# FoX sample attention with the queries stationary: one head's products in four 32-column tiles, and key biases by a one-hot product

## The diff under test

The sample part of FoX is turned round.
- For one head, the 64 query columns are split in two groups `a` of 32 columns (four sequences each). The 32 query columns are the stationary operand, loaded into one of four 32-column tiles of the array, tile r for sequence 4a + r; that sequence's 256 cached keys move. The result has queries (of all four sequences; only those of sequence r in tile r are wanted) on partitions and keys along the row. The 64 new keys are added in the same way. Two banks, 4 + a, hold the two groups.
- The key bias comes first into the same banks: `batch_rows` (one-hot rows for head and sequence, float32r, written for each head by GpSimd) is stationary and `bias_s` (high and low part of all key biases, made once in turn 0) moves, 320 columns. The prompt gets its bias from `head_rows` and `bias_p`, which takes the place of the `ones` by `neg_c` products.
- The softmax of the sample runs on 128 partitions and two groups; the causal mask serves the new keys alone. Rows of tile r that belong to the other three sequences are computed and never read. Normalising moves behind the values.
- The probabilities are turned (six transposes), the own values are two products of 64 rows of contraction with 128 columns, and the cached values move in 32-column tiles: 16 products of 128 columns. The 2 x 128 x 128 result is normalised and turned to features (two transposes), and the wanted 8 columns of each sequence are copied out.
- Steps are earlier: sample softmax at step 0, values at step 4, the end at step 7 instead of 9. The loads of keys for the second head go from s = 28 to 30, those of values from 26 and 36 to 25 and 33.
- Turn 0 has a little more setup on PE (biases and masks, behind blocks of units 6 and 8).

```diff
-            def past_logit(q, r):
-                b, g = r // PAGES, r % PAGES
-                return pe.matmul(bank(5, g * SAMPLE + b * NT, NT), keys[:, r, :], q[:, SEQ + b * NT:SEQ + (b + 1) * NT],
-                                 start=True, stop=True)
-            def past_value(r):
-                b, g = r // PAGES, r % PAGES
-                return add(bank(3, SEQ + b * NT, NT), values[:, r, :], probs_st[:, g, b * NT:(b + 1) * NT], stop=g == 1)
...
+                if step == -1 and n == 0:
...
+                    pe.wait_ge(on["batch_rows_ready"], head + 1)
+                    for a in range(2):
+                        add(bank(4 + a, 0, T), batch_rows[:, a, :], bias_s, start=True)
+                if step == -1 and n == 1:
+                    pe.wait_ge(on["keys_landed"], 16 * NB * PAGES * (head + 1))
+                    for a in range(2):
+                        for r in range(4):
+                            b = 4 * a + r
+                            add(psum[32 * r:32 * r + 32, 4 + a, 0:2 * P], q[:, SEQ + 32 * a:SEQ + 32 * a + 32],
+                                keys[:, PAGES * b:PAGES * b + PAGES, :].rearrange("p g k -> p (g k)"))
+                        for r in range(4):
+                            last = add(psum[32 * r:32 * r + 32, 4 + a, 2 * P:2 * P + SAMPLE], q[:, SEQ + 32 * a:SEQ + 32 * a + 32],
+                                       k[:, SEQ:T], stop=r == 3)
+                    last.then_inc(on["fox_qk_done"], 1)
...
+                    if n == 3:
...
+                        of_head = head_rows[:, head:head + 1].to_broadcast([P, P])
+                        add(bank(6, 0, P), of_head, bias_p[:, 0:P], start=True)
+                        add(bank(6, 0, P), q[:, 0:P], k[:, 0:P], stop=True)
+                        add(bank(6, P, 2 * P), of_head, bias_p, start=True)
+                    if n == 4:
+                        add(bank(6, P, 2 * P), q[:, P:2 * P], k[:, 0:2 * P], stop=True).then_inc(on["fox_logits_done"], 1)
+                if step == 2 and n < 6:
...
+                    if n < 4:
+                        turn(bank(7, n * P, P), probs_s[:, n // 2, (n % 2) * P:(n % 2) * P + P], P)
+                    else:
+                        last = turn(bank(2, (n - 4) * P, P, SAMPLE), probs_s[:, n - 4, 2 * P:2 * P + SAMPLE], P)
...
+                if step == 4 and n == 0:
+                    pe.wait_ge(on["fox_probs_st_ready"], 2 * head + 2)
+                    for a in range(2):
+                        add(bank(4 + a, 0, DH), own_st[:, a, :], v_tok[0:SAMPLE, 2, :], start=True)
+                if step == 4 and n == 1:
+                    pe.wait_ge(on["values_landed"], 16 * NB * PAGES * (head + 1))
+                    for a in range(2):
+                        for g in range(PAGES):
+                            for r in range(4):
+                                last = add(psum[32 * r:32 * r + 32, 4 + a, 0:DH], probs_st[:, PAGES * a + g, 32 * r:32 * r + 32],
+                                           values[:, PAGES * (4 * a + r) + g, :], stop=g == 1 and r == 3)
...
+                if step == 6 and n < 2:
+                    if n == 0:
+                        pe.wait_ge(on["fox_o_s_ready"], head + 1)
+                    last = turn(bank(7, 160 * n, P), o_s[:, n, :], P)
```

More of the change, by code:

```diff
@@ L168, in hybrid_step @@
         v_tok = part(4096, 3, DH)
[L169 to L174, removed]
+        probs = part(4480, 3 * P)
+        probs_t = part(4864, 3, P)
+        probs_s = part(5248, 2, 5 * SAMPLE)
+        o_s = part(5248, 2, DH)
+        own_st = part(5504, 2, P, rows=SAMPLE)
+        probs_st = part(5888, 2 * PAGES, P)
+        bias_s = b_high[:, KT - 1, :]
+        bias_p = b_low[:, KT - 1, 0:SEQ]
         scan_fox = part(320, T, rows=FH)
@@ L179, in hybrid_step @@
         w_a2 = part(960, GH * DK, rows=RANK, start=32)
+        lf_past = part(1472, PAGES, NB * FH)
+        later = part(1600, P)
+        causal_t = part(1728, SAMPLE, rows=SAMPLE)
+        causal_four = part(0, 2, P, rows=SAMPLE)
+        minus_head = part(256, NB * FH)
+        c_four = part(1792, 2, P, rows=FH, start=64)
         square = part(0, T)
@@ L355, in _ @@
             pool.dma_start(lfT[:, :], lf_rows).then_inc(on["lf_stored"], 16)
+            pool.wait_ge(on["scan_ready"], 1)
+            for head in range(FH):
+                if head:
+                    pool.wait_ge(on["fox_qk_done"], head)
+                for at in (0, SAMPLE):
+                    rows = slice(at, at + SAMPLE)
+                    of_batches = ident[rows, rows].rearrange("p (a j h) -> p a j h", a=2, h=FH)[:, :, :, head:head + 1]
+                    link(pool.tensor_copy(batch_rows[rows, :, :].rearrange("p a (j x) -> p a j x", j=4),
+                                          of_batches.to_broadcast([SAMPLE, 2, 4, 32])))
+                pool.sem_inc(on["batch_rows_ready"], 1)
             pool.wait_ge(on["lf_stored"], 16)
@@ L1001, in first_turn @@
                     pe.wait_ge(on["c_rows_ready"], 1)
[L1002 to L1004 removed]
+                    for k in range(2):
+                        turn(bank(2, FH * k, FH), c_rows[:, k * P:(k + 1) * P], FH, 64)
+                    for a in range(2):
+                        last = turn(bank(2, FH * (2 + a), FH), c_four[:, a, :], FH, 64)
                     last.then_inc(on["c_turned"], 1)
+                if s == 6 and n == 2:
+                    pe.wait_ge(on["constants_ready"], 1)
+                    for a in range(2):
+                        last = turn(bank(5, SAMPLE * a, SAMPLE), causal_four[:, a, :], SAMPLE)
+                    last.then_inc(on["causal_turned"], 1)
+                    minus = minus_head[64:64 + FH, :]
+                    add(bank(6, 0, SAMPLE, SAMPLE), minus, c_rows[:, SEQ:T], start=True)
+                    add(bank(6, SAMPLE, SEQ, SAMPLE), minus, c_rows[:, 0:SEQ], stop=True).then_inc(on["bias_done"], 1)
                 if s == 8 and n == 2:
                     pe.wait_ge(on["lf_past_landed"], 16 * NB * PAGES)
[L1008 to L1011 removed]
+                    add(bank(7, 0, P, SAMPLE), lf_past[:, 0, :], later, start=True)
+                    add(bank(7, 0, P, SAMPLE), lf_past[:, 1, :], ones[:, :])
+                    add(bank(7, P, P, SAMPLE), lf_past[:, 1, :], later, stop=True).then_inc(on["bias_done"], 1)
             def gla(i, s, n):
```

248 lines of the change are left out of this document (113 added, 135 removed).

## The program it belongs to

```python
def fox_sample(q, k, v, lf, k_cache, v_cache, lf_cache, page_table):      # 8 sequences, 8 new tokens each, 8 heads
    c_past = jnp.cumsum(lf_past, axis=1)                                  # over 2 pages of 128 cached rows
    c_past = c_past - c_past[:, -1:, :]
    cq = jnp.cumsum(lf, axis=1).transpose(0, 2, 1)
    # for each of the 2 pages
    s = jnp.einsum('bthd,bphd->bhtp', q, kp) * scale + (cq[..., None] - cp[:, :, None, :])
    # ... running max, exp, sum, and acc += p @ vp; then the 8 new tokens among themselves, causal
    s = jnp.einsum('bthd,bshd->bhts', q, k) * scale + (cq[..., None] - cq[:, :, None, :])
    # ...
    return (acc / l[..., None]).transpose(0, 2, 1, 3)
```

## The kernel as it stood

| | |
|---|---|
| median of three runs | 1954.51 us |
| the profiled execution's own time | 1951.31 us |
| its span, first to last instruction | 1949.6 us |
| PE busy (weight loads: PEld) | 1924.8 us, 99% (1875.2 us, 96%) |
| DVE busy | 965.5 us, 50% |
| ACT busy | 678.2 us, 35% |
| DMA queue of loads and stores (q1), share of 16 engines | 46.3% |

### One profiled run, no edit

One profiled execution on the slowest core, in us unless ns is written; L12 is line 12 of the kernel. 1 busy time (PEld: TensorE's weight loads), 2 busy tenths in 40 slices (PEclk: granted clock), 3 DMA queues, 4 the chain that ended last, 5 costly groups with the idle time before them and its releaser, 6 DMA issues.

```text
span 1949.6 us, 31114 instructions
## 1 busy us (share of the span) xinstructions
PE 1924.8 (99%) x13005; PEld 1875.2 (96%) x13005; DVE 965.5 (50%) x1321; ACT 678.2 (35%) x904; POOL 7.2 (0%) x30
## 2 busy tenths in 40 slices
PE   8999999999999999999999999999999999999996
PEld 7999989998999899999999999999999999999996
DVE  7554445345444543566555444444444444444454
ACT  6332223222323223434443333333333333333343
POOL 1000000000000000000000000000000000000000
PEclk9999999999999999999999999999999999999998
DMA  6365426443644453445445444544455444544443
GB/s 230 111 183 165 152 95 211 135 161 113 196 130 152 140 175 125 152 168 180 150 138 159 146 135 150 170 152 151 125 161 160 150 144 134 175 142 150 136 145 109
DMA packets 129342, 295.26 MB, mean 151 GB/s; under 512 B 15770, under 2 KB 59298, under 8 KB 129202
## 3 DMA queue, kind: packets, MB, share of 16 engines
q1 hardware_dynamic: 121666, 284.54, 46.3%
q10 hardware_dynamic: 7504, 8.72, 1.3%
q0 software_dynamic: 32, 0.01, 0.0%
HBM read 283.25 MB, written 9.97 MB: 150 GB/s over the span
## 4 chain that ended last, share of the span: by engine, by line
PE 98%; DVE 1%; DMA 0%; ACT 0%; issue 0%; DVEq 0%; SPq 0%
PE banks L971 32%; PE banks L972 29%; PE banks L973 29%; PE banks L984 4%; PE banks L981 1%; PE banks L1073 1%; PE banks L1031 1%; PE banks L1063 1%; PE banks L1039 0%; DVE a_low L856 0%; DMA weights_raw<-in_w_project 0%; PE banks L1020 0%; DVE weights_low L583 0%; DVE gates L864 0%; DVE gates L958 0%; PE banks L997 0%
## 5 line engine op out<-in xcount | busy, mean ns | idle before, releaser
L583 DVE TENSOR_TENSOR weights_low<-weights_raw,weights_high 128x1024 fp32r<-128x1024 f32 (+2 forms) x530 | 605.9, 1144 | 605.0 <-ACT weights_high L379 602.2
L379 ACT ACTIVATE weights_high<-weights_raw 128x1024 fp32r<-128x1024 f32 (+2 forms) x530 | 524.3, 991 | 660.9 <-PE banks L973 656.2
L971 PE MATMUL banks<-a_high,weights_high 128*128 128x320 f32 x2224 | 731.2, 329 | 0.4 <-DVE weights_low L583 0.4
L972 PE MATMUL banks<-a_low,weights_high 128*128 128x320 f32 x2224 | 688.2, 309 | 0.0
L973 PE MATMUL banks<-a_high,weights_low 128*128 128x320 f32 x2224 | 687.7, 309 | 0.0
L971 PE MATMUL banks<-b_high,weights_high 128*128 128x320 f32 x1664 | 515.5, 310 | 0.1
L973 PE MATMUL banks<-b_high,weights_low 128*128 128x320 f32 x1664 | 514.8, 309 | 0.0
L972 PE MATMUL banks<-b_low,weights_high 128*128 128x320 f32 x1664 | 514.8, 309 | 0.0
L971 PEld LDWEIGHTS banks<-a_high,weights_high 128*128 128x128 f32 x2224 | 419.2, 188 | 21.9 <-issue 15.0
L972 PEld LDWEIGHTS banks<-a_low,weights_high 128*128 128x128 f32 x2224 | 419.4, 189 | 0.6
L973 PEld LDWEIGHTS banks<-a_high,weights_low 128*128 128x128 f32 x2224 | 417.7, 188 | 0.0
(11 more groups left out here) (195 smaller groups left out, 751.2 us busy)
## 6 DMA issues: line engine op xcount, KB each, us to landing
weights_raw<-in_w_gate_up SPq DMA_DIRECT2D x176, 512.0 KB, 3.5
weights_raw<-in_w_project SPq DMA_DIRECT2D x160, 512.0 KB, 3.5
weights_raw<-in_w_down_a SPq DMA_DIRECT2D x64, 384.0 KB, 3.1
weights_raw<-in_w_down_b SPq DMA_DIRECT2D x64, 320.0 KB, 2.9
weights_raw<-in_w_merge SPq DMA_DIRECT2D x32, 512.0 KB, 3.3
weights_raw<-in_w_out SPq DMA_DIRECT2D x32, 512.0 KB, 3.6
area<-in_cache_kT SPq DMA_DIRECT2D x128, 64.0 KB, 2.4
area<-in_cache_v SPq DMA_DIRECT2D x128, 64.0 KB, 2.4
```

What stands on the lines that cost most here:

```text
L379: act.activation(high[:, u % SLOTS, 0:n], raw[:, u % SLOTS, 0:n], ACT.Copy).then_inc(on["high_ready"], 1)
L583: dve.tensor_tensor(low[:, u % SLOTS, 0:n], raw[:, u % SLOTS, 0:n], high[:, u % SLOTS, 0:n].bitcast(F32), ALU.subtract).then_inc(on["low_r ...
L971: pe.matmul(bank(b, 0, T), w_high, x_high[:, k, :], start=first and n == 0, stop=False, skip_group_check=True)
L972: pe.matmul(bank(b, 0, T), w_high, x_low[:, k, :], start=False, stop=False, skip_group_check=True)
```

## Measured

Faster: a run takes 2.4% less time than it did.

The changed kernel takes **1906.85 us** (median of four runs, 1905.34 to 1908.32) against 1953.57 for the kernel before (four runs), a ratio of 0.976 with a 95% interval of 0.9745 to 0.9774. That is 46.7 us less. The time that rival 2 gave, four streams at once, was 1908 us.

A forecast was written before the change was run, and what follows sets the result against it. PE's own instruction stream was taken as the bound. A head would cost 9.85 us against 12.9, 24 us less for eight, with some 2 us of setup added: 1954.5 - 22 = 1932 us, range 1908 to 1956.

The forecast's parts named there:

- rival 2: In the column-tiled gaps: four tiles stream at once, a head costs 6.9 us, 46 us less, 1908 us; chance 0.14.
- The prices of everything on the whole array: Per head on PE, outside the column tiles: kept parts 1.95 us, new parts 2.25 us, priced from distances between starts.
- The setup in turn 0: Extra transposes and products on PE in turn 0, forecast to add some 2 us.
- Entering and leaving a column-tiled group: Logits and values gaps: 0.3 us for a group in 32-column tiles, bounds 0.17 and 0.40.
- The cover of the other engines: Units 20 to 30: other engines' slack hides their moved work; a failed cover would cost up to 3.5 us a head.
- PE starts its matmuls in program order: Tiled gaps: pass 2 waits for pass 1, then the next tile starts; each product costs one stream and one short load.
- The two terms that rested on it: Column-tiled gaps of a head under program order: logits 3.0 us, values 2.65 us.
- rival 1: Column-tiled gaps: no overlap between tiles, 12.5 us a head, logits 4.5 and values 3.8, 1953 us, no change; chance 0.12.
- Rival 3: Column-tiled gaps: no overlap and every 32-column load exposed, 14.4 us a head, slower at 1968 us; chance 0.10.
- the forecast's own range: Whole kernel: 1921 to 1936 us, from bounds on entering a tiled group, its loads and the one-hot products.

## Afterwards

### Why the prediction was wrong

**What held.** PE's stream was the bound and is the bound. The prices of everything on the whole array, with those read off neighbouring rows, were right to 0.02 us: the one-hots of the sample 0.293 (0.29), the prompt's two gaps 0.454 and 0.430 (together 0.88, for 0.24 + 0.63), six transposes 0.67 (0.66), own values 0.836 (0.84), three value products 0.66, two transposes at the end 0.22. The setup in turn 0 measured 1.8 us (2). Entering and leaving a column-tiled group is 0.34 us in both gaps (1.42 less a tile's streams of 4 x 0.216 + 4 x 0.055, and 1.21 less 8 x 0.109), for 0.3 with bounds of 0.17 and 0.40. The cover of the other engines held too: VectorE ends the sample's maxima at 304.97 in turn 1 and ScalarE its exponentials at 306.57, and PE wants them at 311.78.

**The step that failed** is "PE starts its matmuls in program order", from which followed that pass 2 waits for pass 1 and that only then the next tile can begin. The rows named for it show products on the whole array, where there is one place to run and order can't be told from a wait for that place; they didn't bear on four tiles. The two terms that rested on it were the whole miss: logits 3.0 for 1.42, values 2.65 for 1.21, together 3.0 us a head and 24 us of the 24.7 between the forecast gain and the measured one (22 and 46.7). What the runs showed in its place: a pass that waits for its tile doesn't hold up the passes behind it while its tile has room, for one that runs and three that wait. So the next tile begins 7 ns after the last one, not a stream of 0.21 us later. The two runs with eight and six passes in a row on a tile show starts out of program order directly.

**Rival 2** had the mechanism, in its words: "If PE keeps the passes of a product apart and fills the other tiles meanwhile". One assumption in its bound was off: I let loads of 32 columns, 0.03 us each, limit four streams. On one tile the second load of a gap does start 28 ns behind the first, but in the changed kernel the loads on different tiles start 7 ns apart, so loads run beside each other. The streams set the pace (0.109 a pass on each tile), and the values came out at 1.21 and not 1.3; the bound of 1.4 for the logits was that of the streams already, 4 x 0.21 + 4 x 0.055 + 0.3.

**Rivals 1 and 3.** One tile alone gave rival 1's gaps (4.66 and 3.81 for 4.5 and 3.8), and its time; with four tiles it didn't happen. Rival 3, every load exposed, is excluded by the same run: even on one tile the eight passes of 256 columns take 312.16 - 310.40 = 1.76 us, 0.22 each, and the stream alone is 0.21. The Trainium skill ("TensorE: Matmul & The Clock Gate", Part 3, The mechanism) says loads overlap running matmuls only in other row groups, though a paragraph ahead of that it also lets a load into the background buffer run ahead. Here all tiles use all rows and loads are hidden all the same, so the trace doesn't bear the row-group rule out for this form.

**On order** the Trainium skill ("TensorE: Matmul & The Clock Gate", Part 3, The mechanism) says that matmuls start and end in program order. The measurement differs for the starts: in the kernels with eight or six passes in a row, a pass of the next tile starts ahead of three older ones. Of the ends no run tells, since the trace models them. The 2.38 times for three column tiles that the Trainium skill gives ("TensorE: Matmul & The Clock Gate", Part 3, Measured speedup vs the span model) agrees in kind; here four tiles did the tiled gaps 4.66 / 1.42 = 3.3 and 3.81 / 1.21 = 3.1 times as fast as one. The Trainium skill doesn't name bfloat16 for this figure in that section, as the prediction did, and puts about 4 ns between tiles there, where the prediction worked out 28; measured were 7.

**The range.** Its low end was rival 2's time to the microsecond, with no spread of its own, though the 0.2% that I gave as the accuracy of a measurement is 4 us. The upper end of the forecast's own range is 2 us too high: the bounds named for it give 0.2 + 0.06 us a head, 1934 and not 1936. And 0.14 was too little for rival 2: the only row against it was about another case.

**The profiled execution** of the changed kernel shows 43.1 us less span than before, not 46.7. Most of the rest lies in turn 0. Windows of PE (stretch in us, length, busy, granted clock, DMA share, GB/s), after and then before:

```profile
35.00:40.00 5.00, 5.00 (x24) 1.00 0.67 203
40.00:47.00 7.00, 7.00 (x23) 0.51 0.26 85
47.00:52.00 5.00, 5.00 (x36) 1.00 0.32 100
```

```profile
40.00:47.00 7.00, 7.00 (x46) 1.00 0.42 131
```

From 40.15 to 46.98 us the granted clock is at its lower level, 1.2 GHz, and PE issues half as many matmuls. Units 4 to 8 take 4.85 us longer than before: units 4 and 5, where the fall lies, 3.06, and units 6 and 8, which hold the setup, 1.8. PE was busy throughout the 5 us ahead of the fall. Of the experiments' profiled executions two have the same stretch at the same place and five don't, so it doesn't belong to every execution; what sets it off no run here tells.

### What to carry to other kernels

Products that use 32 of the array's columns are worth offering to all four column tiles in turn, even if each is made of several passes: with up to four passes in a row on a tile the orders tried here took the same time (1906.85 and 1906.59 us), with six 16 us more and with eight 30. A trace in which an operation has only one place to run says nothing of how it is ordered when there are four; such a step wants its own rival with a real chance and a range that goes past it. And rows of zeros are cheap: a group of products in half the rows cost 0.34 to 0.39 us more here than the same group padded to 128.

### What the runs showed of the hardware

- Column tiles run side by side. In the changed kernel their first passes start 7 ns apart, and each tile then goes at its own stream's pace: 0.216 us for 256 float32 columns, 0.109 for 128, 0.055 for 64.
- What fits every order tried: each tile takes one running and three waiting passes; the program's order holds the others back only when the next tile in order is full. Four orders of the same products (gaps of 1.42, 1.46, 2.79 and 4.08 us for the logits) follow from this one rule, the third of them forecast by it. What the limit counts is not told apart: passes, their loads, or whole products, since every product here has two passes and four passes are always two products.
- Loads of 32 stationary columns run beside each other and beside streams: on four tiles they start 7 ns apart, on one tile the second starts 28 ns behind the first, and even on one tile a pass of 256 columns costs no more than 0.22 us.
